# Experts of a mixture layer run in another order: pairs by size, the one left over behind the first pair

**Profiler page.** One profiled execution on the slowest core, in us unless ns is written; L12 is line 12 of the kernel. 1 busy time (PEld: TensorE's weight loads), 2 busy tenths in 40 slices (PEclk: granted clock), 3 DMA queues, 4 the chain that ended last, 5 costly groups with the idle time before them and its releaser, 6 DMA issues.

```text
span 1828.8 us, 22614 instructions
## 1 busy us (share of the span) xinstructions
PE 1639.2 (90%) x8655; PEld 943.3 (52%) x8656; DVE 523.1 (29%) x994; ACT 394.9 (22%) x798; POOL 75.6 (4%) x92
## 2 busy tenths in 40 slices
PE   4798989999997999888778999799997999999671
PEld 1683677888885874667323444334443444444220
DVE  0565675333326556756100000000000000000015
ACT  1423535223223434502001000100001000000101
POOL 2000001000000100210000000000000000000002
PEclk8899999999999998996998999899998999999896
DMA  9335517433425245543799989899797656655992
GB/s 328 112 116 198 191 63 251 138 101 106 161 92 207 92 152 185 192 139 151 270 388 329 383 321 381 304 331 330 273 337 263 243 198 227 217 202 207 390 390 92
DMA packets 203113, 413.87 MB, mean 226 GB/s; under 512 B 11624, under 2 KB 53224, under 8 KB 202992
## 3 DMA queue, kind: packets, MB, share of 16 engines
q1 hardware_dynamic: 195712, 390.64, 59.6%
q0 software_dynamic: 5264, 18.04, 3.1%
q10 hardware_dynamic: 2016, 3.54, 0.5%
HBM read 400.64 MB, written 11.53 MB: 225 GB/s over the span
## 4 chain that ended last, share of the span: by engine, by line
PE 79%; DMA 7%; DVE 5%; issue 3%; ACT 2%; SPq 2%; ACTq 1%; POOL 0%; DVEq 0%; POOLq 0%
PE ps L1786 26%; PE ps L2107 16%; PE ps L2151 9%; PE ps L2118 6%; PE ps L2112 4%; PE ps L2164 3%; DMA qkv<-in_w_moe_up 3%; PE ps L1718 3%; PE ps L2158 2%; PE ps L1880 2%; SPq L606 1%; DMA gu_ring<-in_w_ada 1%; PE ps L1845 1%; PE ps L2059 1%; PE ps L2134 1%
## 5 line engine op out<-in xcount | busy, mean ns | idle before, releaser
L1632 DVE TENSOR_TENSOR cst<-cst,ps 128x256 f32<-128x256 f32 (+2 forms) x92 | 34.3, 373 | 821.2 <-ACT cst L1032 821.2
L2107 PE MATMUL ps<-gu_ring,hT 128*128 128x512 f32 x384 | 178.8, 613 | 24.4 <-issue 24.4
L1786 PE MATMUL ps<-d_ring_parts,scratch_parts 128*128 128x512 f32 (+1 forms) x444 | 172.7, 389 | 14.3 <-DVE hT_parts L1132 9.5
L1039 ACT ACTIVATE cst<-ps 128x256 f32<-128x256 f32 (+1 forms) x92 | 31.7, 345 | 522.4 <-PE ps L2134 522.4
L2107 PEld LDWEIGHTS ps<-gu_ring,hT 128*128 128x128 f32 x384 | 73.3, 197 | 114.0 <-issue 114.0
L1786 PE MATMUL ps<-gu_ring_parts,scratch_parts 128*128 128x512 f32 (+1 forms) x336 | 128.3, 382 | 0.0
L1786 PE MATMUL ps<-d_ring_parts,hT_parts 128*128 128x512 f32 (+1 forms) x312 | 119.0, 381 | 0.0
L1786 PE MATMUL ps<-gu_ring_parts,o_parts 128*128 128x512 f32 x264 | 103.8, 393 | 0.0
L1786 PEld LDWEIGHTS ps<-d_ring_parts,scratch_parts 128*128 128x128 f32 x444 | 84.8, 191 | 32.2 <-issue 9.3
L2112 PE MATMUL ps<-gu_ring,hT 128*64 128x512 f32 x288 | 72.9, 649 | 28.2 <-issue 16.4
L2151 PE MATMUL ps<-gu_ring,cst 128*128 128x512 f32 x192 | 88.2, 602 | 0.0
(11 more groups left out here) (335 smaller groups left out, 2422.8 us busy)
## 6 DMA issues: line engine op xcount, KB each, us to landing
gu_ring<-in_w_ada SPq DMA_DIRECT2D x48, 1024.0 KB, 7.6
gu_ring<-in_w_moe_gate SPq DMA_DIRECT2D x96, 512.0 KB, 7.5
gu_ring<-in_w_moe_up SPq DMA_DIRECT2D x96, 512.0 KB, 8.7
gu_ring<-in_w_moe_down SPq DMA_DIRECT2D x96, 512.0 KB, 7.6
d_ring<-in_w_moe_gate SPq DMA_DIRECT2D x48, 512.0 KB, 8.2
d_ring<-in_w_moe_up SPq DMA_DIRECT2D x48, 512.0 KB, 9.7
d_ring<-in_w_moe_down SPq DMA_DIRECT2D x48, 512.0 KB, 6.2
gu_ring<-in_w_in SPq DMA_DIRECT2D x16, 1024.0 KB, 7.3
```

Of the source, the lines that this page charges most:

```text
L1632: dve.tensor_tensor(hid_e[0:rows, k % 2, 0:f], hid_e[0:rows, k % 2, 0:f], ps[0:rows, 6 + k % 2, f:2 * f], ALU.mult).then_inc(hid_ready, 1 ...
L1786: ins = pe.matmul(out, a, w, start=(start and n == 0), stop=(stop and n == 2))
L2107: ins = pe.matmul(ps[:, bank, :].rearrange("p (a f) -> p a f", a=2), hT[:, kc, col:col + P], wt[:, :, FC * h:FC * h + FC], start=st, stop=sp_)
```

**Old kernel.**

| what | before |
|---|---|
| median of 3 runs | 1825.63 us (1825.37 to 1827.47) |
| the profiled execution: its time, span | 1830.76 us, 1828.8 us |
| TensorE (PE) busy | 1639.2 us, 90% |
| VectorE (DVE), ScalarE (ACT) busy | 523.1 us, 394.9 us |
| HBM read, mean rate | 400.64 MB, 225 GB/s |
| start of the copy that ends each body (L1048) | 956.4 (expert 0, 64 slots), 1153.5 (160 + 32), 1380.4 (192 + 32), 1696.2 (288 + 32), 1791.0 us (64, alone) |

**Task.**

```python
def moe_swiglu(h, w_router, wg, wu, wd):      # h: 384 tokens x 1024, wg/wu: 8 x 1024 x 2816, wd: 8 x 2816 x 1024
    logits = (h @ w_router).astype(jnp.float32)
    top_v, top_i = lax.top_k(logits, 2)
    top_p = jax.nn.softmax(top_v, axis=-1)
    gates = jnp.sum(jax.nn.one_hot(top_i, 8) * top_p[..., None], axis=-2)
    act = jax.nn.silu(einsum('bnd,edf->bnef', h, wg)) * einsum('bnd,edf->bnef', h, wu)
    return einsum('bnef,efd->bnd', act * gates[..., None], wd)
...
xs = layer_norm(ALPHA * xs + gate * moe_swiglu(...), ln_gain, ln_bias)
```

**Modification.** The large experts are ranked by size, largest first, the small ones smallest first, and paired in that order. Of the experts left over, the smallest takes the place behind the first pair. With these inputs the pairs are the same as before, and the order is: expert 0, the pair 288 + 32, the lone 64, the pair 192 + 32, the pair 160 + 32. The last body is now a pair. The fetch of the early rows gets a semaphore of its own (`early_go`), and a pair that is last fetches and folds them behind its stores.

```diff
@@ gpsimd
-            for when, dst, landed in ((0, early_rows, early_landed), (1, late_rows, late_landed)):
-                pool.wait_ge(rows_out, STORES * (NE + when))
+            for dst, when, go, landed in ((early_rows, 0, (early_go, 1), early_landed),
+                                          (late_rows, 1, (rows_out, STORES * (NE + 1)), late_landed)):
+                pool.wait_ge(*go)
                 for i in range(NT):
                     pool.indirect_dma_start(dst[:, i, :], None, y_rows[0:ROWS_MAX, :],
...
@@ scalar, expert
                     if k < len(steps):
                         silu_step(k)
+                    if k == 1 and not partner:
+                        with act.If(t == NE - 1):
+                            act.wait_ge(rows_out, STORES * NE).then_inc(early_go, 1)
...
                 if left:
                     act.wait_ge(y_act, t * HELD + HELD * (turns + 1)).then_inc(rows_out, left)
+                if partner:
+                    with act.If(t == NE - 2):
+                        act.wait_ge(rows_out, STORES * (NE + 1)).then_inc(early_go, 1)
...
@@ vector, the order
+            dve.scalar_tensor_tensor(out=ranks[:, 1, :], in0=size[:, :], scalar=-8.0, in1=order_of, op0=ALU.mult,
+                                     op1=ALU.subtract)
+            dve.scalar_tensor_tensor(out=ranks[:, 0, :], in0=size[:, :], scalar=8.0, in1=order_of, op0=ALU.mult,
+                                     op1=ALU.subtract)
...
-            link(dve.tensor_tensor(compared, wanted[:, :, :].unsqueeze(2).broadcast_to([P, 2, NE, NE]),
-                                   low.rearrange("p (e f) -> p e f", e=NE).unsqueeze(1).broadcast_to([P, 2, NE, NE]),
+            link(dve.tensor_tensor(compared, ranks[:, :, :].unsqueeze(2).broadcast_to([P, 2, NE, NE]),
+                                   ranks[:, :, :].unsqueeze(3).broadcast_to([P, 2, NE, NE]), ALU.is_gt))
+            link(dve.tensor_copy(before, compared[:, 1, :, :]))
+            link(dve.tensor_tensor(compared, compared, wanted[:, :, :].unsqueeze(2).broadcast_to([P, 2, NE, NE]),
                                    ALU.mult))
...
+            dve.tensor_scalar(counted[:, 0:1], counted[:, 2:3], -2.0, 2.0, ALU.mult, ALU.add)
...
+            dve.tensor_scalar(counted[:, 0:1], counted[:, 0:1], 0.0, None, ALU.min)
             link(dve.tensor_reduce(rest_turn, in_turn, AX, ALU.add))
...
+            dve.tensor_scalar(ranks[:, 0, :], rest_turn, 0.5, counted[:, 0:1], ALU.is_lt, ALU.mult)
+            dve.tensor_scalar(rest_turn, rest_turn, counted[:, 3:4], None, ALU.add)
+            link(dve.tensor_scalar(ranks[:, 1, :], ahead_of[:, 0, :], 0.5, 1.0, ALU.is_gt, ALU.add))
             gathered(9)
+            link(dve.tensor_tensor(rest_turn, rest_turn, ranks[:, 0, :], ALU.add))
+            dve.scalar_tensor_tensor(out=ahead_of[:, 0, :], in0=ahead_of[:, 0, :], scalar=2.0, in1=ranks[:, 1, :],
+                                     op0=ALU.mult, op1=ALU.add)
...
@@ vector, expert
                     ins.then_inc(y_dve, count)
+                if partner:
+                    with dve.If(t == NE - 2):
+                        for i in range(NT):
+                            fold(i)
```

More of the change, by code:

```diff
@@ L71 @@
 C_ORDER = C_LEVEL + 11
-C_END = C_ORDER + 3 * 8
+C_END = C_ORDER + 2 * 8
 SLOTS_PADDED = 1088
@@ L194, in shape_constants @@
     c[:, C_ORDER + NE:C_ORDER + 2 * NE] = e
-    c[:, C_ORDER + 2 * NE:C_ORDER + 3 * NE] = np.where(e % 2, e, 99)
     c[:, C_LOW:C_LOW + 64] = (e[None, :] < e[:, None]).reshape(-1)
@@ L291, in build @@
         base = sb("base", [P, NE])
-        stacked = sb("stacked", [P, 4, NE])
-        ordered = sb("ordered", [P, 4, NE + 2])
+        stacked = sb("stacked", [P, 5, NE])
+        ordered = sb("ordered", [P, 5, NE + 2])
+        ranks = sb("ranks", [P, 2, NE])
         padded = sb("padded", [P, NE])
@@ L303, in build @@
         alone = sb("alone", [P, 2, NE])
-        leads = sb("leads", [P, NE])
         table_f = sb("table_f", [P, 6, TABLE])
@@ L337, in build @@
         mixed_end = hT[:, :, :].rearrange("p k t -> p (k t)")[:, 0:D]
[L338 to L341, removed]
+        turned = small[:, 0:5 * NE * NE].rearrange("p (n a e) -> p n a e", n=5, a=NE)
+        compared = small[:, 5 * NE * NE:7 * NE * NE].rearrange("p (n a e) -> p n a e", n=2, a=NE)
+        in_turn = small[:, 7 * NE * NE:8 * NE * NE].rearrange("p (a e) -> p a e", a=NE)
+        before = small[:, 8 * NE * NE:9 * NE * NE].rearrange("p (a e) -> p a e", a=NE)
         rope_a = o_flat[:, 0:512]
@@ L439, in build @@
         rows_cleared = sem("rows_cleared")
+        early_go = sem("early_go")
         rows_placed = sem("rows_placed")
@@ L1497, in _ @@
             order_of = cst[:, C_ORDER + NE:C_ORDER + 2 * NE]
-            odd_turn = cst[:, C_ORDER + 2 * NE:C_ORDER + 3 * NE]
             link(dve.tensor_scalar(groups[:, :], size[:, :], 2.5, None, ALU.is_gt))
@@ L1527, in _ @@
             link(dve.tensor_reduce(ahead_of[:, :, :], compared, AX, ALU.add))
+            gathered(7)
+            rest, rest_turn = alone[:, 0, :], alone[:, 1, :]
             link(dve.scalar_tensor_tensor(out=wanted[:, :, :], in0=ahead_of[:, :, :], scalar=counted[:, 2:3],
                                           in1=wanted[:, :, :], op0=ALU.is_lt, op1=ALU.mult))
-            gathered(7)
-            rest, rest_turn = alone[:, 0, :], alone[:, 1, :]
+            dve.tensor_copy(stacked[:, 4, :], large)
@@ L1532, in _ @@
             link(dve.tensor_tensor(rest, some, large, ALU.subtract))
+            dve.tensor_scalar(counted[:, 0:1], counted[:, 2:3], -2.0, 2.0, ALU.mult, ALU.add)
             dve.tensor_scalar(counted[:, 3:4], counted[:, 2:3], 2.0, 1.0, ALU.mult, ALU.add)
             link(dve.tensor_tensor(rest, rest, little, ALU.subtract))
-            dve.tensor_scalar(ahead_of[:, :, :], ahead_of[:, :, :], 2.0, 1.0, ALU.mult, ALU.add)
-            link(dve.tensor_tensor(in_turn, rest.unsqueeze(1).broadcast_to([P, NE, NE]),
-                                   low.rearrange("p (e f) -> p e f", e=NE), ALU.mult))
@@ L1538, in _ @@
-            dve.tensor_tensor(ahead_of[:, :, :], ahead_of[:, :, :], wanted[:, :, :], ALU.mult)
+            link(dve.tensor_tensor(in_turn, rest.unsqueeze(1).broadcast_to([P, NE, NE]), before, ALU.mult))
+            dve.tensor_scalar(counted[:, 0:1], counted[:, 0:1], 0.0, None, ALU.min)
             link(dve.tensor_reduce(rest_turn, in_turn, AX, ALU.add))
-            dve.tensor_tensor(little, little, ahead_of[:, 0, :], ALU.add)
-            link(dve.scalar_tensor_tensor(out=rest_turn, in0=rest_turn, scalar=counted[:, 3:4], in1=rest, op0=ALU.add,
-                                          op1=ALU.mult))
+            dve.tensor_scalar(ranks[:, 0, :], rest_turn, 0.5, counted[:, 0:1], ALU.is_lt, ALU.mult)
@@ L1543, in _ @@
+            dve.tensor_scalar(rest_turn, rest_turn, counted[:, 3:4], None, ALU.add)
+            link(dve.tensor_scalar(ranks[:, 1, :], ahead_of[:, 0, :], 0.5, 1.0, ALU.is_gt, ALU.add))
             gathered(9)
-            link(dve.tensor_tensor(little, little, ahead_of[:, 1, :], ALU.add))
-            link(dve.tensor_tensor(rest_turn, rest_turn, little, ALU.add))
+            link(dve.tensor_tensor(rest_turn, rest_turn, ranks[:, 0, :], ALU.add))
+            dve.scalar_tensor_tensor(out=ahead_of[:, 0, :], in0=ahead_of[:, 0, :], scalar=2.0, in1=ranks[:, 1, :],
+                                     op0=ALU.mult, op1=ALU.add)
@@ new lines, in _ @@
+            dve.tensor_scalar(ranks[:, 0, :], ahead_of[:, 1, :], 0.5, 2.0, ALU.is_gt, ALU.add)
+            link(dve.tensor_tensor(rest_turn, rest_turn, rest, ALU.mult))
+            link(dve.scalar_tensor_tensor(out=ahead_of[:, 1, :], in0=ahead_of[:, 1, :], scalar=2.0, in1=ranks[:, 0, :],
+                                          op0=ALU.mult, op1=ALU.add))
+            link(dve.tensor_tensor(ahead_of[:, :, :], ahead_of[:, :, :], wanted[:, :, :], ALU.mult))
+            link(dve.tensor_tensor(rest_turn, rest_turn, ahead_of[:, 1, :], ALU.add))
@@ L1546, in _ @@
+            link(dve.tensor_tensor(rest_turn, rest_turn, ahead_of[:, 0, :], ALU.add))
             dve.tensor_tensor(in_turn, rest_turn.unsqueeze(1).broadcast_to([P, NE, NE]),
@@ L1551, in _ @@
             link(dve.tensor_reduce(stacked[:, 1, :], before, AX, ALU.add))
-            link(dve.tensor_tensor(turned, stacked[:, :, :].unsqueeze(2).broadcast_to([P, 4, NE, NE]),
-                                   in_turn.unsqueeze(1).broadcast_to([P, 4, NE, NE]), ALU.mult))
+            link(dve.tensor_tensor(turned, stacked[:, :, :].unsqueeze(2).broadcast_to([P, 5, NE, NE]),
+                                   in_turn.unsqueeze(1).broadcast_to([P, 5, NE, NE]), ALU.mult))
             gathered(11)
-            dve.tensor_scalar(leads[:, :], odd_turn, counted[:, 3:4], None, ALU.is_lt)
             link(dve.tensor_reduce(ordered[:, :, 0:NE], turned, AX, ALU.add))
             base_t, row_t, kind_t, expert_t = [ordered[:, q, :] for q in range(4)]
```

(7 more changed lines are left out.)

**Forecast.** TensorE was taken to limit the pairs and weights the lone expert; 7.5 (folds) + 4.5 (stores) + 4 (VectorE's exit) + 1 (ordering) - 3 (seams) = 14 us on 1825.6, thus 1839.5 us, range 1830 to 1847.

**Effect.** The kernel now needs 0.76% more time.

The changed kernel takes 1836.87 us (median of 5 runs, 1834.48 to 1838.95) against 1825.37 us (1819.77 to 1827.47) beside it: 11.5 us more, a ratio of 1.0076 with a 95% interval of 1.0057 to 1.0095. The profiled execution after took 1838.95 us, with a span of 1837.1 us.

The account below looks back on a forecast made before the run.

Parts of the forecast that it names:

- the end: Stretch behind the last body: gets longer, as the early rows are fetched only when the last pair's rows are stored.
- The folds: Behind the last pair's stores: fetching and folding the early rows into x, hidden before, lies ahead of the norm, 7.5 us.
- The stores of the pair: At the end: nine transfers (5.74 us of issue) where the lone expert had two (1.21 us), 4.5 us more.
- The exit of VectorE: At the end, behind the folds: VectorE must leave the expert's body, 4 us with the weight traffic over.
- The seams: Body changes between experts: number stays, a pair follows a light expert twice and a pair once, 3 us saved.
- The lone expert: Body of 64 slots, still behind the 288 pair: limited by weights, takes its 95 us again.
- The longer ordering chain: On VectorE ahead of the first expert: may delay that expert by 1 us.
- The strongest other side: Next pair's weights stream behind the lone expert's, two seams shrink 8 us each, VectorE's exit free: about 1821 us; faster 0.09.

**Why the prediction was right, and where it was off.**

The forecast was a slowdown of 14 us, to 1839.5 us, and the kernel became 11.5 us slower, 1836.87 us against 1825.37 us. A body is the code of one pair or of the lone expert (64 slots); the 288 pair is the expert with 288 slots and its partner, and so on.

**The main cause is the end.** With a pair as the last body, the early rows, those of each token's earlier expert, can only be fetched when that pair has stored, and the three folds of them into x, 7.45 us on VectorE, lie on the path to the layer norm; while the lone expert waited for its weights, the folds had been free. In the traces the stretch behind the last body's closing copy grew from 37.8 to 51.1 us, 13.3 us. It was shown from both sides: with the fetch and the folds put back inside the last pair (some rows are then read before they are written) and the new order kept, the kernel took 1826.79 us; with the old order, and only the fetch and the folds put behind the end, it took 1833.59 us against 1824.69 us.

**The folds** were forecast at 7.5 us and measured 7.45 us.

**The stores of the pair** were forecast at 4.5 us, the whole difference of the issue times (5.74 against 1.21 us). The gap from the first store to the first fetch grew by 2.7 us only: the last of the pair's nine stores holds 32 KB, and the fetch follows 2.0 us after their issue ends (1795.12 to 1797.17), where behind the lone expert's two, of 128 KB, it followed after 3.7 us. The pair's extra copies out of PSUM, 1.0 us, had been left out of the sum. Together that is 3.7 us; with the folds hidden in the last pair, the end was still 3.2 us longer than before.

**The exit of VectorE** from the last body was forecast at 4 us and measured 1.9 us. The wait was foreseen and its size too large: it was scaled from the three changes into a pair's body (26.2 us), in whose 25 us stretches 379 to 394 GB/s stream, while this one happens when the weights are all in. That the traffic makes the difference was not tried.

**The seams**, the changes from one body to the next, were forecast to give back 3 us, since a pair follows a light expert twice. That step failed. Of the three pairs two became shorter, by 2.0 and 1.6 us, and the 160 pair, now behind another pair, became 4.1 us longer (197.0 to 201.1): 0.5 us lost in sum. Of the 4.1 us, 2.6 are a wait of TensorE for token columns that VectorE copies; VectorE came to that body only after 17.6 us without visible work.

**The lone expert** was to take its 95 us again, and took 91.6 us instead of 94.8. That step failed too, since the fetch of the early rows, which falls into the time in which this expert waits for its weights, had been counted at nothing. With the old order, and only the fetch and the folds moved behind the end, the lone expert took 90.6 us, and 1.6 MB less was moved in it (365 GB/s over 90.6 us, 366 GB/s over 94.8 us). In all eight traces of this study it takes 92.8 to 94.8 us with the fetch in it and 89.8 to 91.6 us without. So these 3.2 us are given back, and the sum came out near partly by luck: the exit (by 2.1 us) and the stores (by 0.8 us) were put too dear and the 3.2 us left out, while the seams were put 3.5 us too cheap.

**The longer ordering chain** on VectorE was forecast at 1 us. From the first gather matmul to the finished table it is 23.7 us before (849.37 to 873.05) and 24.1 us after (845.11 to 869.19): 0.4 us. As measured, the terms add up to about 11 us, beside the 11.5 us by the medians.

**The strongest other side**, that the lone expert's new place would shrink two seams by 8 us each, did not happen: TensorE's waits for nothing visible at the three changes into a pair fell from 24.4 to 22.9 us only.

**What an undone part may hide.** Putting only the lone expert back to the end, with the pairs still by size, gave 1839.1 us and not about the 1824.69 us of before, as had been expected. The end was as short as before, 38.2 us, but the pair behind the 288 pair then began with a 10.1 us wait of TensorE for ScalarE. The 192 pair took 238.0 us there, against 225.4 us behind the lone expert. So the lone expert behind the largest pair is worth 12.6 us to the order by size, and the change as a whole pays for it at the end.

The Trainium skill, in "Runtime: NRT & Kernel Launch", section "Instruction fetch mechanics", says that a taken branch to a target outside the loaded window makes the engine wait for a DMA fetch of the code. The traces agree in kind: in those of before and after, TensorE stands 7.1 to 9.3 us at each jump into a body with nothing else to wait for, and packets of the DMA queues of the kind `instruction` fall into every change. Where ScalarE stands 22.4 to 22.7 us, behind the 288 pair when a pair follows, 8 such packets of 8 KB on the queue q14 fall into the change, against 3 to 5 where it stands 14.7 to 16.0 us, between other pairs. That these fetches are what holds ScalarE there was not tried.

**What to carry to other kernels.**

Before moving the lightest stage away from the end, list what runs hidden in it: here three folds were free because the last stage waited for weights, a fetch cost that stage 3.2 to 4.2 us, and the stage that took its place cannot hide the two, since it produces rows that they need. An engine that is almost idle in the stages (VectorE, 1.0 of 25 us in the 160 pair) still sets the time once its work stands behind the last product. When stages are reordered, look at each pair of neighbours, not at the stages: the same body took 225 us or 238 us by what stood ahead of it.

**What had not been expected of the hardware.**

- At a jump into other code TensorE stood 7.1 to 9.3 us before and after the change, ScalarE 9.1 to 22.7 us with its stores' issue, VectorE 4.8 to 17.6 us ahead of a pair before and after, and 1.9 us once the weights were in.
- ScalarE's gap behind the 288 pair was 22.4 to 22.7 us in three kernels when a pair followed and 16.7 to 16.9 us when the lone expert followed in the middle, but 9.8 us when the lone expert followed as the last body of the old kernel. On the queue q14, 8, 3 to 4 and 2 packets of 8 KB of the kind `instruction` fell into these changes. Each pair's body has an extra branch in the new code; with ScalarE's moved from the end of the body to its second step the gap was 16.7 us instead of 16.9, and whether the branch is the reason was not tried.
- The kernel before spread from 1816.75 to 1832.75 us over 25 runs, as wide as the effect, so the changes were read from medians and from stretches that recur in several traces: the 160 pair took 196.0 to 197.0 us behind expert 0 in four of them, the 192 pair 225.4 to 225.5 us behind the lone expert in three.
